# Hybrid decoder layer on eight cores: Q, K and merged heads of the attention stage turned by DMA instead of TensorE

## The chip, the cores and the metric

One Trainium2 chip, all 8 cores. Each core computes half of one sequence of the batch (2048 of 4096 tokens, after a pass over the 2048 earlier ones), with no traffic between cores. The metric is the device time of the slowest core in microseconds (us); lower is better.

## The reference

One layer of a decoder with two parallel token mixers (d_model 1024, batch 4, sequence 4096):

```
h  = rmsnorm(x); z = h @ w_in
A  = retention of rotated q, k (4 heads of 128), v (4 x 256), group norm, silu gate
Bt = dilated causal window attention, 3 head groups, (window, dilation) = (128,1), (512,4), (2048,16),
     4 heads of 128 each; q and k RMS-normed per head, scaled by a gain and rotated;
     groups merged by their softmax denominators
x  = x + w_o( sig(g_A) * (A @ w_ret_out) + sig(g_B) * (Bt @ w_att_out) )
x  = x + w_down( relu(rmsnorm(x) @ w_up)^2 )
x  = x + sig(rmsnorm(x) @ w_ple_gate) * (p @ w_ple_proj)
```

## The kernel before

Stages: retention (about 0 to 320 us of the span), attention (to about 775), the gates and output projections (to about 1035), the MLP (to about 1430), the last gated term. Each engine has a program of its own. For the first three stages every engine walks through one list, `SEQ`, of events `(time, what, index)` sorted by a planned time in us; each engine picks the events that concern it and does them in that order. The planned times only set orders; the true times come from semaphores.

Attention runs over the groups in the order dilation 16, 4, 1 (`GROUPS`). A step takes 128 tokens of one residue class. It projects K (`zk`), V (`zv`) and, for an own step, Q (`zq`): eight matmuls each, TensorE into banks `pz[0]`, `pz[1]` (K and Q items `n` in turn, `n % 2`) and `pz[2]` (V). A step with `own` false has only K and V, of the tokens ahead of the core's own. Dilation 16 has 16 pairs of such a step and an own one, dilation 4 has 4 and 16 own, dilation 1 has 1 and 16 own: 69 steps, 48 of them own, 117 items of K or Q.

What happens to an item that ends at planned time `e`: `sq`, squares with row sums on ScalarE, per head, out of the bank into `tB`; `ab`, the two products of the rotation on VectorE (DVE), out of the bank into `tA` and `tB`, waiting for `sq` (`b_sq`); `ln`, root of the sums, on ScalarE; `add`, their sum on GpSimd (POOL); `sc`, scaling by the root into `qkf` (bf16) on VectorE (K of dilation 16 skips it: `raw_k`, its factor goes into the exponential); `tr`, four 128x128 transposes on TensorE into the bank `pt`, at `e + LAG` with `LAG` 7.0; `cp`, the copy of `pt` into `kst` (ring of 5) or `qT` (ring of 3), on VectorE, or on ScalarE for K of dilation 1. Then for each own step `q`, at `s = e + LAG + 1.6`: `S`, scores (for dilation 1 with a mask added by a matmul); `ex`, exponentials on ScalarE; `mk`, masks, half on POOL and half on VectorE; `U`, the product with the values; `ut`, sums kept in `ut` and carried between groups through the memory `scr_att` (`ut_in`, `mg_in`). For dilation 1, `ob` divides by the denominator, `ob_tr` turns the result by four transposes, `ob_cp` copies it on ScalarE into `oTt` and SP stores it to `scr_o`; `load_oT(tg)` loads 512 tokens of it into `oTg` for the gate stage, the first of them after the last step's rotation tables are done.

Weights: `w_second` brings K, Q, V weights of dilation 4 as three loads of 1 MB, `w_next` 0 those of dilation 1 at the end of the first group, `w_part` eight loads of 0.5 to 1 MB for the gate stage during the third group, `w_g67` and `w_next` 2 the rest at its end (sizes in bf16; the source is float32, cast by POOL's DMA queue). SP's queue carries everything else, the transposes by DMA of the retention stage (`x_dt`, `k_dt`, `q_dt`, `rb_dt`) and of the gate stage (`e_dt`) among them.

## Time and profile before

| what | value |
|---|---|
| runs | 1563.85 us median of 3 (1562.1 to 1567.37) |
| profiled execution | 1561.74 us, span of its slowest core 1560.6 us |
| PE, DVE, ACT, POOL busy | 93%, 45%, 40%, 50% of the span |
| granted TensorE clock, mean by core | 0.986 to 0.991 |
| DMA | 142.65 MB, mean 91 GB/s |
| attention stage, PE busy | 91 to 93% |

The share of busy time is an average over stages; the rows further down are by stage. A "busy" share of a stage divided by its number of steps gives what an engine needs per step. PE's matmuls overlap, so their cost is read from start to start.

### The profile page before, as it was taken

How to read it: one execution, taken by the hardware profiler on the slowest of the kernel's cores; microseconds unless marked ns; L12 is line 12 of the kernel's file. 1: busy time of each engine (PE TensorE's matmuls, PEld its weight loads, DVE VectorE, ACT ScalarE, POOL GpSimd, SP SyncE). 2: the span in 40 equal slices, each digit the busy share in tenths (PEclk: the TensorE clock that was granted, in tenths of full speed). 3: DMA queues.
4: the chain of work that ended last, by engine and by line, in shares of the span. 5: the costliest groups of instructions: out<-in, count | busy, mean ns of one | idle time of the engine just before them, and what ended most of it. 6: DMA issues, size and time to landing. Idle time of an engine off the chain costs nothing.

```text
span 1560.6 us, 27486 instructions; the slowest of 8 cores (1545.2 to 1560.6 us)
## 1 busy us (share of the span) xinstructions
PE 1447.4 (93%) x7671; PEld 734.8 (47%) x7824; DVE 696.8 (45%) x1172; ACT 620.2 (40%) x2102; POOL 778.3 (50%) x801
## 2 busy tenths in 40 slices
PE   4979999889899899999889999998999999999998
PEld 2435544356666555555444444443444444444443
DVE  2635666455656777777622333420320410401444
ACT  3833443267667666677612222222013022022322
POOL 3736777557666777866422222245126035045444
PEclk9999999899999999999999999999999999999999
DMA  7994565713422723547682203298330331201544
GB/s 170 223 200 78 99 132 105 114 43 73 87 66 50 157 75 101 113 111 143 114 136 84 73 18 84 54 149 135 54 55 1 55 54 22 34 14 22 123 119 116
DMA packets 177250, 142.65 MB, mean 91 GB/s; under 512 B 97232, under 2 KB 156496, under 8 KB 177104
## 3 DMA queue, kind: packets, MB, share of 16 engines
q1 hardware_dynamic: 131296, 91.96, 23.5%
q0 software_dynamic: 45808, 48.93, 20.9%
q8 instruction: 69, 1.13, 0.3%
q14 instruction: 77, 0.63, 0.1%
HBM read 150.19 MB, written 19.14 MB: 109 GB/s over the span
## 4 chain that ended last, share of the span: by engine, by line
PE 72%; DMA 8%; issue 6%; DVE 5%; ACT 4%; POOL 3%; SPq 1%; DVEq 0%; ACTq 0%; POOLq 0%
PE pz L794 42%; PE ps L794 21%; DMA sb_actT<-sb_rb 2%; PE pt L799 2%; PE po L794 2%; DMA sb_rtb<-rtabs 2%; DVE sb_tB L1424 1%; DMA sb_actT<-sb_xnE 1%; ACT sb_tB L1235 1%; DVE sb_qkf L1450 1%; POOL sb_kf L1617 1%; PE ps L995 1%; DMA sb_oTg<-scr_o 1%; DMA sb_wb<-w_in 1%; ACT sb_rb L1218 1%
## 5 line engine op out<-in xcount | busy, mean ns | idle before, releaser
L794 PE MATMUL pz<-sb_wb,sb_hT_own 128*128 128x512 bf16 x1611 | 384.2, 381 | 4.6 <-DVE sb_rtB L1346 1.2
L1589 POOL TENSOR_TENSOR sb_aT<-sb_rl 128x512 bf16<-128x512 f32 x128 | 133.3, 1045 | 244.0 <-ACT sb_rl L1152 243.9
L794 PEld LDWEIGHTS pz<-sb_wb,sb_hT_own 128*128 128x128 bf16 x1664 | 177.0, 113 | 138.7 <-issue 4.5
L794 PE MATMUL pz<-sb_actT,sb_wu 128*128 128x512 bf16 x1004 | 223.2, 382 | 5.2 <-ACT sb_rl L1152 4.1
L794 PE MATMUL ps<-sb_wdn,sb_aT 128*128 128x512 bf16 x1002 | 222.5, 379 | 3.2 <-DVE sb_x_t L1519 2.0
L1152 ACT ACTIVATE sb_rl<-pz 128x512 f32<-128x512 f32 x128 | 76.4, 597 | 318.1 <-PE pz L794 306.6
L1704 POOL TENSOR_TENSOR sb_tA<-sb_tA,sb_tB 128x512 f32<-128x512 f32 x85 | 127.6, 1502 | 97.9 <-DVE sb_tB L1424 95.7
L1519 DVE TENSOR_TENSOR sb_x_t<-ps,sb_x_t 128x512 f32<-128x512 f32 x64 | 44.1, 691 | 266.2 <-PE ps L794 266.2
L794 PEld LDWEIGHTS pz<-sb_actT,sb_wu 128*128 128x128 bf16 x1024 | 100.7, 98 | 127.1 <-issue 7.9
L794 PEld LDWEIGHTS ps<-sb_wdn,sb_aT 128*128 128x128 bf16 x1024 | 100.1, 98 | 123.1 <-issue 2.5
L1235 ACT ACTIVATE sb_tB<-pz 128x128 f32<-128x128 f32 x468 | 123.0, 281 | 40.3 <-PE pz L794 38.9
L794 PE MATMUL pz<-sb_wb,sb_hT_pre 128*128 128x512 bf16 x446 | 112.8, 392 | 22.6 <-DVE sb_rtB L1346 11.9
L794 PE MATMUL pz<-sb_hT_own,sb_Wg 128*128 128x512 bf16 x486 | 112.5, 382 | 3.7 <-ACT sb_gr L1295 3.3
L1295 ACT ACTIVATE sb_gr<-pz,sb_bgT 128x512 f32<-128x512 f32 x64 | 43.7, 687 | 163.4 <-PE pz L794 163.4
L1422 DVE TENSOR_TENSOR sb_tA<-pz,sb_cg 128x512 f32<-128x512 f32 x117 | 80.2, 686 | 43.0 <-ACT sb_tB L1235 41.1
L1235 ACT ACTIVATION_READ_ACCUMULATOR sb_tB<-pz 128x1 f32 x468 | 99.1, 212 | 0.0
L1496 DVE TENSOR_TENSOR sb_m<-ps,sb_gr 128x512 f32<-128x512 f32 x63 | 43.2, 691 | 111.8 <-PE ps L794 104.9
L794 PEld LDWEIGHTS pz<-sb_wb,sb_hT_pre 128*128 128x128 bf16 x464 | 55.1, 128 | 62.5 <-issue 32.7
L1424 DVE TENSOR_TENSOR sb_tB<-pz,sb_cg 128x512 f32<-128x512 f32 x117 | 79.6, 680 | 0.0
L794 PEld LDWEIGHTS pz<-sb_hT_own,sb_Wg 128*128 128x128 bf16 x496 | 48.8, 98 | 62.4 <-issue 4.8
L799 PE MATMUL pt<-sb_ident,sb_qkf 128*128 128x128 bf16 x468 | 45.1, 218 | 30.7 <-DVE sb_qkf L1450 23.5
L1519 DVE TENSOR_TENSOR sb_x_own_rows<-ps,sb_x_own_rows 128x512 f32<-128x512 f32 x64 | 44.3, 691 | 58.9 <-PE ps L794 58.9
(197 smaller groups left out, 2171.1 us busy)
## 6 DMA issues: line engine op xcount, KB each, us to landing
sb_wb<-w_in POOLq DMA_DIRECT2D x15, 1024.0 KB, 15.3
sb_tab<-atabs SPq DMA_DIRECT2D x69, 128.0 KB, 3.0
scr_att<-sb_ut SPq DMA_DIRECT2D x32, 264.0 KB, 2.0
sb_xt<-x_pre SPq DMA_DIRECT2D x16, 512.0 KB, 8.6
sb_xt<-x_own SPq DMA_DIRECT2D x16, 512.0 KB, 4.6
sb_wu<-w_up POOLq DMA_DIRECT2D x8, 1024.0 KB, 12.5
sb_wdn<-w_down POOLq DMA_DIRECT2D x8, 1024.0 KB, 17.0
y<-sb_ot SPq DMA_DIRECT2D x16, 512.0 KB, 2.9
```

Source lines behind the costliest of these rows:

```text
L794: ins = pe.matmul(out, l, r, start=(i == 0), stop=(i == n - 1))
L799: ins = pe.transpose(dst[:, off + b * 128:off + (b + 1) * 128], src[:, b * 128:(b + 1) * 128], k.ident[:])
L995: ins = pe.matmul(k.ps[pr][:, c0:c0 + 128], k.kst[(m - 1 + kk) % KR][:, h * 128:(h + 1) * 128], k.qT[i % 3][:, h * 128:(h + 1) * 128], sta ...
L1152: act.activation(out=k.rl1[u % 2][:], in_=k.pz[u % 3][:], func=AF.Relu).then_inc(k.e_rl, 1)
L1235: ins = act.activation(out=k.tB[i % 3][:, hs], in_=k.pz[i % 2][:, hs], func=AF.Square, accum_out=k.ss4[i % 3][:, h:h + 1])
L1295: act.activation(out=k.gr[n % 4][:], in_=k.pz[which][:], func=AF.Sigmoid, bias=k.bgT[:, which * 8 + i % 8:which * 8 + i % 8 + 1]).then_inc ...
L1422: dve.tensor_tensor(out=hv(k.tA[i % 3][:], 4, 128), in0=hv(z, 4, 128), in1=k.cg[i % 4][:, 0:128].unsqueeze(1).to_broadcast([128, 4, 128]), ...
L1424: dve.tensor_tensor(out=k.tB[i % 3][:].rearrange("p (h a f) -> p h a f", h=4, a=2), in0=swap_view(z, 4), in1=halves(k.cg[i % 4][:, 128:256 ...
L1496: dve.tensor_tensor(out=(k.m1, k.m2)[which][:], in0=bank[:], in1=k.gr[n % 4][:], op=ALU.mult).then_inc(k.g_m2, 1)
L1519: dve.tensor_tensor(out=xh, in0=quarters(k.ps[hf][:]), in1=xh, op=ALU.add).then_inc(k.e_x, 1)
L1589: pool.tensor_tensor(out=k.aT[:, j, tg * 512:(tg + 1) * 512], in0=k.rl1[u % 2][:], in1=k.rl1[u % 2][:], op=ALU.mult).then_inc(k.e_aT, 1)
L1704: pool.tensor_tensor(out=out[:], in0=k.tA[i % 3][:], in1=k.tB[i % 3][:], op=ALU.add).then_inc(k.b_add, 1)
```

## The change

1. The `tr` and `cp` events go. SP issues a DMA transpose `dt` from `qkf` straight into `kst` or `qT`, planned at `e + LAG_DT` (5.0). Semaphores `b_kT`, `b_qT` count its landing; `S` waits on them and on no copy.
2. `LAG` is 9.4: scores, value product and what follows are 2.4 planned us later in the order (except those of the last own step).
3. `ab` comes before `sq`: VectorE waits for the projection, ScalarE's squares wait for `ab` and are written back into the bank `pz`, and the bank is free when they are done.
4. `ob_tr` and `ob_cp` go: SP stores `ob` as it is, and `load_oT` turns while loading, by four DMA transposes of 128x512. The first 512 tokens have a tile of their own and are loaded in the middle of group three, the second at the start of the gate stage (`own_in`); the first `x_row` waits for 16 groups of the gate stage.
5. The weight loads `w_second`, `w_third` (the old `w_next` 0) and `w_part` come in blocks of 256 KB (two of eight row blocks by 512 columns), 12, 12 and 24 of them, spread over the steps.

```diff
-LAG = 7.0
+LAG = 9.4
+LAG_DT = 5.0
...
-                if g == 2 and r in (3, 6, 9):
-                    ev += [(at, "w_second", r // 3 - 1)]
+                if g == 2 and 2 <= r < 14:
+                    ev += [(at, "w_second", r - 2)]
                 if g == 0:
-                    ev += [(at + STEP_PRE + (n + 0.5) * STEP_OWN, "w_part", i) for i, n in enumerate((0, 2, 4, 6, 8, 9, 11, 12))]
+                    ev += [(at + STEP_PRE + (0.5 * n + 0.5) * STEP_OWN, "w_part", n) for n in range(24)]
...
-                        s = e + LAG + 1.6
+                        s = e + (LAG if q < 3 * NT - 1 else 7.0) + 1.6
...
-                            ev += [(s - (14.0 if j == 0 else 7.5), "mg_in", j), (s + 4.5, "ob", j), (s + 8.4, "ob_tr", j), (s + 8.8, "ob_cp", j)]
+                            ev += [(s - (14.0 if j == 0 else 7.5), "mg_in", j), (s + 4.5, "ob", j), (s + 7.6, "ob_st", j)]
+                            if j == 5:
+                                ev += [(s + 8.0, "oT_in", 0)]
...
-                ev += [(at + 0.1, "w_next", 0)]
+                ev += [(at + 0.1 + 9.5 * n, "w_third", n) for n in range(12)]
...
-        return [(e + 0.1, "sq", n), (e - 4.5, "tb", n), (e + 0.7, "ab", n), (e + 2.0, "ln", n), (e + 2.9, "add", n),
-                (e + 4.4, "sc", n), (e + LAG, "tr", n), (e + LAG + 0.4, "cp", n)]
+        return [(e + 1.4, "sq", n), (e - 4.5, "tb", n), (e + 0.1, "ab", n), (e + 2.6, "ln", n), (e + 1.7, "add", n),
+                (e + 4.4, "sc", n), (e + LAG_DT, "dt", n)]
...
             if n >= 2:
-                pe.wait_ge(k.b_ab, n - 1)
+                pe.wait_ge(k.b_sq, n - 1)
...
         if what == "S":
             m = step_of(i)
-            pe.wait_ge(k.b_cp, ATT.copy_no[("tr", ATT.steps[m]["nq"])])
+            pe.wait_ge(*k_turned(k, m - 1))
+            pe.wait_ge(*k_turned(k, m))
+            pe.wait_ge(*q_turned(k, i))
...
         if what == "sq":
-            act.wait_ge(k.b_z, i + 1)
+            act.wait_ge(k.b_ab, i + 1)
...
-                ins = act.activation(out=k.tB[i % 3][:, hs], in_=k.pz[i % 2][:, hs], func=AF.Square,
+                ins = act.activation(out=k.pz[i % 2][:, hs], in_=k.pz[i % 2][:, hs], func=AF.Square,
                                      accum_out=k.ss4[i % 3][:, h:h + 1])
...
-            dve.wait_ge(k.b_sq, i + 1)
+            dve.wait_ge(k.b_z, i + 1)
             dve.wait_ge(k.b_cg, i + 1)
...
     def load_oT(tg):
-        if tg >= 1:
+        if tg == 0:
+            for i in range(2):
+                sp.wait_ge(k.m_out[i], 16 * 2)
+        if tg == 1:
+            sp.wait_ge(k.b_cg, ATT.n)
+        if tg >= 2:
             sp.wait_ge(k.g_bz, 16 * tg)
         for i in range(4):
-            sp.dma_start(out=k.oTg[:, :, i * 128:(i + 1) * 128],
-                         in_=k.scr_o[4 * tg + i].rearrange("p (c t) -> p c t", c=4)).then_inc(k.g_oT, 16)
+            sp.dma_start_transpose(out=k.oTg[tg][:, :, i * 128:(i + 1) * 128], in_=k.scr_o[4 * tg + i]).then_inc(k.g_oT[tg], 16)
...
+        if what == "dt":
+            if raw_k(i):
+                sp.wait_ge(k.b_add, i + 1)
+            else:
+                sp.wait_ge(k.b_sc, scaled(i))
+            m = ATT.item_step[i]
+            if i == 0:
+                sp.wait_ge(k.r_o, 2 * NT)
+            if ATT.is_k(i):
+                if m >= KR:
+                    sp.wait_ge(k.b_S, 2 * ATT.reader(m - KR) + 2)
+                sp.dma_start_transpose(out=hv(k.kst[m % KR][:], 4, 128), in_=k.qkf[i % 4][:]).then_inc(k.b_kT[m % KR], 16)
+            else:
+                q = ATT.steps[m]["q"]
+                if q >= 3:
+                    sp.wait_ge(k.b_S, 2 * (q - 3) + 2)
+                sp.dma_start_transpose(out=hv(k.qT[q % 3][:], 4, 128), in_=k.qkf[i % 4][:]).then_inc(k.b_qT[q % 3], 16)
...
-        if what == "ob_cp":
-            sp.wait_ge(k.b_cp, ATT.copy_no[("ob_tr", i)])
-            sp.dma_start(out=k.scr_o[i], in_=k.oTt[i % 2][:]).then_inc(k.m_out[i % 2], 16)
-            if i == 13:
-                sp.wait_ge(k.b_cg, ATT.n)
-                load_oT(0)
+        if what == "ob_st":
+            sp.wait_ge(k.m_ob, i + 1)
+            sp.dma_start(out=k.scr_o[i], in_=k.ob[i % 2][:]).then_inc(k.m_out[i % 2], 16)
```

## Rows read from the trace of the kernel before

**Rows 1.** The page, busy time of each engine over the span.
```profile
PE 1447.4 (93%) x7671; PEld 734.8 (47%) x7824; DVE 696.8 (45%) x1172; ACT 620.2 (40%) x2102; POOL 778.3 (50%) x801
```

**Rows 2.** Busy time by stretch: three attention groups, then the handover to the gates.
```profile
core 6: us, PE busy (x) PEld busy (x) DVE busy (x) ACT busy (x) POOL busy (x), PEclk, DMA share, GB/s
...
349.00:497.00 148.00, 134.93 (x867) 92.61 (x884) 85.63 (x170) 103.26 (x524) 99.81 (x95) 1.00 0.30 70
560.00:620.00 60.00, 55.24 (x379) 32.74 (x385) 47.45 (x90) 37.13 (x185) 46.21 (x41) 1.00 0.26 82
655.00:760.00 105.00, 97.87 (x702) 53.64 (x714) 80.11 (x146) 74.50 (x326) 66.32 (x60) 1.00 0.56 115
...
770.00:800.00 30.00, 20.69 (x108) 9.97 (x108) 7.12 (x15) 7.83 (x12) 5.81 (x6) 0.83 1.14 172
```

**Rows 3.** Chain that ended last, 330 to 800 us: start, length, piece.
```profile
347.85 0.68 DVE sb_tB L1424
...
495.70 0.68 DVE sb_tB L1424
...
567.16 0.68 DVE sb_tB L1424
...
574.33 0.68 DVE sb_tB L1424
...
671.97 1.15 ACT sb_tB L1235 x8
...
760.25 1.14 ACT sb_tB L1235 x8
```

**Rows 4.** Timeline of PE, first group: start, length, line, operation.
```profile
408.29 0.61 PE L995 MATMUL ps<-sb_qT,sb_kst 128*128 128x128 bf16 x8
...
408.73 1.91 PE L794 MATMUL pz<-sb_wb,sb_hT_own 128*128 128x512 bf16 x8
...
410.47 0.39 PE L799 MATMUL pt<-sb_ident,sb_qkf 128*128 128x128 bf16 x4
...
410.70 1.90 PE L794 MATMUL pz<-sb_wb,sb_hT_pre 128*128 128x512 bf16 x7
...
412.89 1.90 PE L794 MATMUL pz<-sb_wb,sb_hT_pre 128*128 128x512 bf16 x8
```

**Rows 5.** Groups by line: transposes of Q and K; busy, mean ns, idle before, releasers.
```profile
L799 PE MATMUL pt<-sb_ident,sb_qkf 128*128 128x128 bf16 x468 | 45.1, 218 | 30.7 <-DVE sb_qkf L1450 23.5 <-ACT sb_oTt L1260 6.7 <-ACT sb_kst L1255 0.4
```

**Rows 6.** Timeline of PE, third group: first mask matmul, then what follows the scores.
```profile
718.23 0.38 PE L990 MATMUL ps<-sb_am,sb_ident 128*128 128x512 bf16 x1
...
719.11 0.39 PE L799 MATMUL pt<-sb_ident,sb_ob 128*128 128x128 bf16 x4
```

**Rows 7.** Groups by line: VectorE's copies of turned rows.
```profile
L1441 DVE COPY sb_kst<-pt 128x512 bf16<-128x512 bf16 x52 | 21.8, 419 | 12.8 <-PE pt L799 12.7
```

**Rows 8.** POOL issuing weight loads: three of 256 KB, then the 1 MB ones grouped.
```profile
761.97 2.17 POOL L1552 DMA_DIRECT2D sb_Wg<-w_in  x3
...
L1552 POOL DMA_DIRECT2D sb_wb<-w_in x15 | 14.1, 943 | 0.0
```

**Rows 9.** DMA queues and issues, 205 to 240 us, SP's issue, then 650 to 755.
```profile
q1 hardware_dynamic: 9404, 4.06, 56.0%
...
sb_qkT<-sb_kf SPq DMA_TRANSPOSE x3, 2.4
...
186.25 1.19 SPq L1887 DMA_TRANSPOSE sb_qkT<-sb_kf  x1
...
q0 software_dynamic: 5488, 5.51, 34.5%
```

**Rows 10.** Chain that ended last: a transpose beside 1 MB loads.
```profile
291.63 10.48 DMA sb_actT<-sb_rb
```

**Rows 11.** Timeline of PE at the handover; in brackets the idle time before.
```profile
774.43 0.38 PE L990 MATMUL ps<-sb_am,sb_ident 128*128 128x512 bf16 x1 [1.65 <-DVE sb_qT L1441]
...
779.31 4.52 PE L794 MATMUL pz<-sb_hT_own,sb_Wg 128*128 128x512 bf16 x15 [3.27 <-ACT sb_gr L1295]
...
788.42 1.86 PE L794 MATMUL ps<-sb_oTg,sb_wao_t 128*128 128x512 bf16 x4 [3.91 <-DMA sb_oTg<-scr_o]
```

138 lines of the change are left out of this document (53 added, 85 removed).

## The prediction

> **What bounds the kernel now.** I read the page first: TensorE (PE) is busy 93% of the span, every other engine 40 to 50% [rows 1]. So only work that PE executes, or a wait that stops PE, can buy time. The table by stages places the change: attention runs from about 320 to 775 us, at full granted clock (1.00), with PE busy 91 to 93% and 7 to 9% idle [rows 2]. The chain that ended last, cut to this stage, gives its periods, since the same piece returns once per period. In the first group (dilation 16; one step over earlier keys and one own step form a pair) it returns every 11.37 us ((495.70 - 347.85)/13); in the second (dilation 4) every 7.17 us; in the third (dilation 1) every 8.03 us ((760.25 - 671.97)/11) [rows 3]. There are 16 pairs, 16 own steps with 4 extra key steps, and 16 own steps with 1 extra.
>
> What is PE doing in a period? The reader should take start-to-start distances, because the length of a matmul overlaps the next one: scores 0.44 us (408.73 - 408.29), a projection of eight matmuls 1.74, four transposes 0.23 (410.70 - 410.47); from 410.70 to 412.89 lie another projection and the value product, which is left with 0.45 [rows 4]. The groups by line show what waits there: the transposes of Q and K had 30.7 us of PE idle in front of them, mostly for the scaled rows from VectorE and for the copy of merged heads on ScalarE; nearly no other matmul of the stage waits [rows 5].
>
> **Ceiling of the gain.** 532 transposes are 133 fours; 133 x 0.23 = 30.6 us of PE slots, plus 30.7 us idle = 61 us.
>
> **Part 1, the transposes leave PE.** Without them PE needs per period: first group 5 x 1.74 + 0.44 + 0.45 = 9.59 us per pair; second 3 x 1.74 + 0.89 = 6.11; third the same, but its scores take 0.88 with the two mask matmuls [rows 6], so 6.55. Now the other engines, busy time per period from the stage table:
> POOL: first group 99.81/148 x 11.37 = 7.7 us, second 46.21/60 x 7.17 = 5.5, third 66.32/105 x 8.03 = 5.1.
> VectorE: 6.6, 5.7 and 6.1; it loses its copies, 0.42 each (3, 2 and 1 per period) [rows 7], so 5.3, 4.8 and 5.7.
> ScalarE: 7.9, 4.4, 5.7, and in the third group also loses its copies of turned rows.
> None is above PE's need yet, but POOL in the second group is at 90% of 6.11.
>
> **Part 2, weights in quarter blocks.** An issue of 256 KB costs POOL 0.72 us (three in 2.17), one of 1 MB about 0.95 [rows 8]. Twelve blocks for three loads in each of the first two groups add 12 x 0.72 - 3 x 0.95 = 5.8 us, 24 for eight in the third add about 10.5. POOL's new load is 8.0 of 9.59 in the first group; in the second, where the blocks really fall within its own 16 steps, 5.5 + 0.54 = 6.06 of 6.11; in the third 5.7 of 6.55. So in the second group POOL is as good as the bound. What the blocks buy is that no transpose can be queued behind a whole megabyte.
>
> **Part 3, squares behind the rotation.** PE's bank is free after rotation plus squares as before, only in the other order: VectorE two times 0.68, ScalarE 1.14. The next user of the bank is two items later, 3.9 us or more, so this hides, even where ScalarE is in the middle of the 2.2 us of exponentials of the first group. It shortens the chain to the scores by about a microsecond, since the addition on POOL no longer waits for the squares. Cost 0; if the cover is gone, up to 0.6 us per pair, 10 us.
>
> **Part 4, the new chain to the scores.** After the Q projection: rotation 1.3, addition 1.3 to 1.6 (in parallel squares and the root), scaling 0.7, DMA transpose 2.4 from issue to landing when alone (128x512, the retention stage) [rows 9], and about 0.5 of handing on: 6.5 us. The new order puts the scores 11.0 planned us behind; in between lie five projections, two value products and one score block, 10.0 us of PE. Slack 3.5 us; if the scaling waits for a rotation on VectorE, 2.1. SP issues two transposes of 1.2 us, a table of 0.4 and one to three transfers of 0.33 per step: 3.1 to 3.8 of 6.1 us. Queued behind a waiting transpose on SP are the next tables and the partial sums; they are issued about 12 us ahead, or read several us later, so I cost that at nothing.
>
> **What a transpose costs under load.** In 205 to 240 us the SP queue moved 4.06 MB in 56% of 35 us = 19.6 us, 2.36 MB of it transposed (three turns each of K and Q, 128 KB, and of input and output rows, 256 KB); the rest at the rate of the second attention group (82 GB/s at 0.26, 315 GB/s) is 5.4 us, so 128 KB transposed take 0.8 us of all 16 engines. A block takes 36.2 us x 0.262/5.51 = 1.7 us [rows 9]. Per period the DMA engines are then busy 3.4 + 2.4 of 9.9 us, 1.9 + 1.6 + 1.3 of 6.5, 4.5 + 1.6 of 7.0. Only the third group comes near full (0.87). A transpose that meets one block should land in 2.4 + 1.7 = 4.1 us, within the slack of 2.1; one that meets two, in 5.8, 1.3 late. The far bound is the transpose of 256 KB that met the 1 MB loads at the end of the retention stage, 10.48 us [rows 10]. I take the near end, because a block is a quarter, and allow 0.3 to 0.45 us a period for collisions and for engines that do not pack perfectly.
>
> The Trainium skill ("VectorE: DVE Perf Modes", The three transpose paths) gives a 128x128 bf16 transpose as 390 ns on TensorE and 1309 ns by DMA, and advises TensorE where PSUM will do. By that figure four blocks would be an estimated 5.2 us, and the sum about 10 us smaller; rows 9 have four blocks in 2.4 us, and rows 4 have four on PE in 0.23, so the trace agrees on the order and not on the size.
>
> **Part 5, merged heads.** The four PE transposes and ScalarE's copy go, the store comes straight from VectorE's rows, and the reload turns them. The first 512 tokens are loaded in the middle of group three; before, they were issued at the end and PE waited. At the handover PE first waited for the last Q (scores at 774.43), then for ScalarE's gates (779.31), then 3.9 us for this load (788.42), and the mean granted clock of 770 to 800 us was 0.83, so that part of it ran at the lower of the two levels (1.2 GHz) [rows 2, 11]. The last 3.9 go. But the last Q and K now travel by DMA beside 3 MB of weights (four quarter loads, then two of 1 MB), so I expect the last scores 2 to 4 us later. Net 3 us gained; bounds -6 (a 10 us landing) to +12 (no wait, full clock). Later reloads cost SP 1.2 us each instead of about 0.6; that of the third 512 tokens has about 8.6 us of gate and retention matmuls before its reader against 4 x 1.2 + 2.4 = 7.2, so 0.
>
> **Sum.** Group one: 16 x (11.37 - 9.9) = 23.5. Group two: 16 x (7.17 - 6.5) = 10.7. Group three: 16 x (8.03 - 7.0) = 16.5. Five extra key steps at about 0.5 = 2.5. Handover 3. Together 56. For the start of the stage, where weights and the end of retention overlap, and the joints between groups, I take back 5: 51 us. The profiled execution took 1561.74 us around a span of 1560.6; 1561.74 - 51 = 1510.7, and as the median of the runs is 2.1 higher, 1513 us.
>
> **The rivals.**
> (a) Another engine's order is the bound. PE's idle was 7 to 9% with no engine over 80% busy, so fixed order already wasted time; for it also speaks POOL at 99% in group two; against it, that the waits fell on the transposes alone. Then the periods are 10.6, 6.9 and 7.5 us: 12.3 + 4.3 + 8.5 + 2 + 2 = 29 saved, 1535 us. 0.19.
> (b) Slower: transposes stuck in the DMA engines behind the blocks, scores waiting in PE's queue. Place: the roughly 36 periods with blocks in flight. The wait recurs about once per 1.6 periods. The change loses its 51 us when each of these periods stops 1.4 us, that is, when the mean landing passes 2.4 + 2.1 + 1.4 x 1.6 = 6.7 us. At the 10.48 us of rows 10 it is (10.48 - 4.5)/1.6 = 3.7 us a period, 135 us, net +84: 1648; at 8 us, 2.2 a period, net +28, 1592. For it: rows 10. Against: blocks of 1.7 us and full use nowhere. 0.07 (the other rivals can't end there).
> (c) No net change: landing about 6.7 us, or the handover giving back. 1564. 0.04.
> (d) More: nearly the whole ceiling, as PE stays at full clock over the handover. 1561.74 - 63 + 2.1 = 1501. 0.12.
> Likeliest, 0.58: 1513, own range 1505 to 1526.
>
> The Trainium skill ("Advanced Engine Details and Errata", X-Bar Transpose) says trn2 transposes are as fast as regular DMAs. By that a 128 KB transpose would load the engines like plain traffic, 0.42 us, and the sum would be 3 us larger; the 0.8 us out of rows 9 disagree.
>
> **Numbers.** Without (b) and (c) 0.89 is left; cutting the ends of (a) and (d), 1498 to 1542 holds 0.8. Two measurements of this kernel tell 0.3% (4.7 us) apart. Faster 0.89, same 0.04, slower 0.07.
>
> **What would show it.** Right: no transposes of PE in the stage; periods near 9.9, 6.5 and 7.0; PE idle below 4% there; transposes landing at 2.4 to 4 us; no 3.9 us wait for the reload. Wrong: PE waiting at the scores for a DMA, above all in group three, and landings beyond 6 us (b); PE waiting for rotations or scaled rows with landings short (a); a handover longer than the 14 us between 774.43 and 788.42.

## The result, and the profile after

The changed kernel takes 1560.3 us (median of 7 runs, six of them between 1558.9 and 1560.8; disturbed runs, one of each kernel here, are left out of the ratio) beside 1568.0 for the kernel before: ratio 0.9954, 95% interval 0.9936 to 0.9973, that is some 7 us faster. Forecast were 1513 us and a gain of 51. The time lies outside the range of 1498 to 1542.

The page of the kernel after, busy time by engine (before: [rows 1]):

```profile
PE 1429.3 (92%) x7292; PEld 707.3 (45%) x7292; DVE 700.3 (45%) x1072; ACT 609.2 (39%) x2069; POOL 800.9 (51%) x835
DMA packets 241695, 157.94 MB, mean 101 GB/s; under 512 B 161680, under 2 KB 220944, under 8 KB 241552
```

TensorE has 18 us less to do and the span is 1 us shorter. So the transposes did leave it, and waits took their place. By stretch (columns as in [rows 2]):

```profile
349.00:497.00 148.00, 138.31 (x792) 92.11 (x791) 83.93 (x141) 112.77 (x568) 116.05 (x112) 1.00 0.56 110
500.00:640.00 140.00, 123.95 (x760) 67.43 (x759) 119.14 (x168) 93.15 (x451) 117.98 (x111) 1.00 0.71 148
640.00:750.00 110.00, 91.57 (x556) 46.76 (x555) 84.76 (x130) 63.81 (x304) 77.84 (x76) 0.95 0.93 151
750.00:800.00 50.00, 33.74 (x166) 15.68 (x164) 17.16 (x30) 14.28 (x45) 16.04 (x18) 0.80 0.81 126
770.00:780.00 10.00, 2.49 (x15) 1.43 (x14) 1.73 (x4) 1.48 (x4) 0.00 (x0) 0.50 1.01 168
```

PE's share rose in the first group, fell to 83% in the third, and in the last row, at the handover, TensorE is nearly idle and at the lower clock. What it waits for, by the waits of PE in 330:490, 500:620, 640:750 and 750:800 (total us, times, longest):

```profile
PE po L1023 <- POOL sb_E L1686: 9.7, 14, 1.0
...
PE po L1023 <- POOL sb_E L1686: 5.2, 6, 1.0
PE pz L807 <- ACT pz L1237: 4.5, 7, 1.0
PE pz L807 <- ACT sb_vaug L1257: 3.6, 3, 1.5
...
PE pz L807 <- ACT pz L1237: 9.8, 7, 2.4
PE ps L998 <- DMA sb_qT<-sb_qkf: 8.5, 3, 6.5
...
PE ps L998 <- DMA sb_qT<-sb_qkf: 11.4, 2, 6.2
```

Group one waits for GpSimd's half of the masks (`sb_E`), group two for the masks, the bank that the squares hold (`pz`) and the copy of V (`sb_vaug`), group three for the bank and for turned Q, the handover mostly for turned Q.

To see what each stretch gained, I read from each core's trace the start of the first projection of each group, of the last projection (`zq` of the last step), and of the first product with `wao_t`. Means of the eight cores of the profiled execution, in us; the forecast column is the kernel before less the terms of the sum (the extra key steps in their groups):

| stretch | before | forecast | after |
|---|---|---|---|
| group one | 187.1 | 163.6 | 174.5 |
| group two | 133.2 | 120.5 | 128.3 |
| group three, to the last projection | 127.8 | 110.8 | 130.1 |
| handover, last projection to `wao_t` | 24.7 | 21.7 | 33.7 |
| from there to PE's end | 762.5 | 762.5 | 763.2 |

The first group gained half of what was forecast, the second four tenths; the third lost 2.3 us and the handover 9. I call these four numbers the stretches below. Two places of the trace show what happened in the last two. First, SP's queue in group three, and PE's scores behind it:

```profile
695.30 6.83 SPq L1822 DMA_TRANSPOSE sb_oTg_t<-scr_o  x4
702.29 1.37 SPq L1903 DMA_TRANSPOSE sb_kst<-sb_qkf  x1
...
706.26 1.92 SPq L1908 DMA_TRANSPOSE sb_qT<-sb_qkf  x1
```

```profile
713.22 0.59 PE L998 MATMUL ps<-sb_am,sb_ident 128*128 128x512 bf16 x1 [6.47 <-DMA sb_qT<-sb_qkf]
```

Then the handover, by the chain that ended last and by PE (before: [rows 11]):

```profile
764.07 12.82 DMA sb_qT<-sb_qkf
```

```profile
767.43 0.58 PE L998 MATMUL ps<-sb_am,sb_ident 128*128 128x512 bf16 x1 [5.18 <-DMA sb_qT<-sb_qkf]
...
777.13 0.58 PE L998 MATMUL ps<-sb_am,sb_ident 128*128 128x512 bf16 x1 [6.24 <-DMA sb_qT<-sb_qkf]
...
781.89 6.33 PE L807 MATMUL pz<-sb_hT_own,sb_Wg 128*128 128x512 bf16 x16 [2.89 <-ACT sb_gr L1287]
...
788.51 1.02 PE L807 MATMUL ps<-sb_oTg_t,sb_wao_t 128*128 128x512 bf16 x4
```

The 3.9 us wait for the reload in [rows 11] is gone, as forecast; 11.4 us for turned Q stand in its place, and 16 gate matmuls take 6.33 us at the lower clock, where 15 took 4.52.

### The profile page after: what moved, and what is told of

Read it like the earlier page. It is cut to its first block, busy times and chain, and to the rows that moved or that the text cites. A ratio compares the mean times of both kernels' runs of the same rounds, so it can differ in the third digit from the quotient of the medians.

```text
span 1559.7 us, 26529 instructions; the slowest of 8 cores (1538.4 to 1559.7 us)
## 1 busy us (share of the span) xinstructions
PE 1429.3 (92%) x7292; PEld 707.3 (45%) x7292; DVE 700.3 (45%) x1072; ACT 609.2 (39%) x2069; POOL 800.9 (51%) x835
## 4 chain that ended last, share of the span: by engine, by line
PE 61%; issue 10%; DMA 10%; DVE 6%; POOL 6%; ACT 4%; SPq 2%; DVEq 0%; POOLq 0%; ACTq 0%
PE pz L807 36%; PE ps L807 20%; DMA sb_actT<-sb_rb 3%; DMA sb_rtb<-rtabs 2%; PE po L807 2%; POOL sb_E L1686 2%; DVE sb_tB L1419 2%; DMA sb_qT<-sb_qkf 2%; ACT pz L1237 2%; DMA sb_actT<-sb_xnE 2%; DVE sb_tA L1417 1%; POOL sb_kf L1597 1%; ACT sb_rb L1222 1%; DMA sb_wb<-w_in 1%; SPq L1875 1%
## 5 line engine op out<-in xcount | busy, mean ns | idle before, releaser
L807 PEld LDWEIGHTS pz<-sb_wb,sb_hT_own 128*128 128x128 bf16 x1664 | 180.9, 113 | 173.0 <-issue 28.0
L1569 POOL TENSOR_TENSOR sb_aT<-sb_rl 128x512 bf16<-128x512 f32 x128 | 133.6, 1047 | 243.5 <-ACT sb_rl L1156 243.5
L1237 ACT ACTIVATE pz<-pz 128x128 f32<-128x128 f32 x468 | 126.2, 274 | 82.2 <-DVE sb_tB L1419 81.8
L807 PEld LDWEIGHTS ps<-sb_wdn,sb_aT 128*128 128x128 bf16 x1024 | 100.1, 98 | 123.1 <-issue 2.5
L1417 DVE TENSOR_TENSOR sb_tA<-pz,sb_cg 128x512 f32<-128x512 f32 x117 | 80.2, 685 | 81.5 <-PE pz L807 47.0
L1430 DVE TENSOR_TENSOR sb_qkf<-sb_tA,sb_rs 128x512 bf16<-128x512 f32 x85 | 92.7, 1090 | 9.9 <-ACT sb_rs L1251 8.4
L1237 ACT ACTIVATION_READ_ACCUMULATOR pz<-pz 128x1 f32 x468 | 91.2, 195 | 0.1
L1419 DVE TENSOR_TENSOR sb_tB<-pz,sb_cg 128x512 f32<-128x512 f32 x117 | 79.3, 678 | 0.0
## 6 DMA issues: line engine op xcount, KB each, us to landing
sb_wu<-w_up POOLq DMA_DIRECT2D x8, 1024.0 KB, 12.7
```

The lines of the kernel that those rows point to most:

```text
L807: ins = pe.matmul(out, l, r, start=(i == 0), stop=(i == n - 1))
L1237: ins = act.activation(out=k.pz[i % 2][:, hs], in_=k.pz[i % 2][:, hs], func=AF.Square, accum_out=k.ss4[i % 3][:, h:h + 1])
L1417: dve.tensor_tensor(out=hv(k.tA[i % 3][:], 4, 128), in0=hv(z, 4, 128), in1=k.cg[i % 4][:, 0:128].unsqueeze(1).to_broadcast([128, 4, 128]), ...
L1419: dve.tensor_tensor(out=k.tB[i % 3][:].rearrange("p (h a f) -> p h a f", h=4, a=2), in0=swap_view(z, 4), in1=halves(k.cg[i % 4][:, 128:256 ...
L1430: dve.tensor_tensor(out=hv(k.qkf[i % 4][:], 4, 128), in0=hv(k.tA[i % 3][:], 4, 128), in1=k.rs4[i % 3][:].unsqueeze(2).to_broadcast([128, 4 ...
L1569: pool.tensor_tensor(out=k.aT[:, j, tg * 512:(tg + 1) * 512], in0=k.rl1[u % 2][:], in1=k.rl1[u % 2][:], op=ALU.mult).then_inc(k.e_aT, 1)
```

## The experiments

Each was run in five rounds, unless said, beside runs of the kernel before; ratios are to the kernel before, with their 95% interval (the changed kernel: 0.9954). 0.001 is 1.6 us.

**1. The reload of merged heads spread out.**

```diff
-                            if j == 5:
-                                ev += [(s + 8.0, "oT_in", 0)]
+                            if 4 <= j < 12 and j % 2 == 0:
+                                ev += [(s + 8.0, "oT_one", j // 2 - 2)]
```

> The changed kernel, with the four transposes that load the first 512 merged tokens in the middle of group three issued one in every second step instead of four at once. Theory R (the reload is what stops group three there): in the changed kernel the four took 6.8 us on SP's queue, the Q transpose behind them landed 6.7 us after its issue, TensorE stood 6.5 us and then ran at the lower clock, 8.5 us for that step. Spread out, that step costs its usual 7.5 us and the kernel takes 7 to 9 us less than the changed one, about 1552 us. Rival V (VectorE's own order of 7.6 us per period bounds group three, the stall only hides slack): at most 2 us less, 1558 us or more. Rival L (every single 128 KB transpose more is too much for the queue): the stall is spread too, 0 to 3 us less.

0.9925 (0.9903 to 0.9948), 1554.5 us. Group three 124.6 us, 5.5 less; the rest unchanged. Theory R: the four transposes in one go were the long step (13.6 to 17.0 us on the eight cores). The gain, 4.5 us by the ratios, is smaller than the 7 to 9 expected.

**2. Value product later in group one.**

```diff
-(s + (4.5 if g else 3.4), "U", q), (s + (5.1 if g else 4.0), "ut", q)]
+(s + (5.5 if q < 14 else 4.5 if g else 3.4), "U", q), (s + (6.1 if q < 14 else 5.1 if g else 4.0), "ut", q)]
```

> The changed kernel, with the value product and the sums of the first 14 own steps of group one planned 1.0 later, which puts the value product of a step behind the next projection of K on TensorE. Theory M (TensorE waits in group one for GpSimd's half of the masks, 1.0 us in each of 15 steps): the wait of 16.5 us at the value product falls below 4, the pair goes from 10.45 to about 9.7 us and the kernel gains 8 to 11 us, about 1550 us. Rival C (a chain of another engine sets the pair's length, so that the wait moves to the next bank or to the scores): pair 10.3 us or more, gain below 3 us, 1557 us or more.

0.9936 (0.9920 to 0.9952), 1555.1 us. Group one 170.9, 3.6 less. The wait for the masks was real, but something close behind it keeps the pair at 10.2 us: between the two expectations, with a total (2.8 us by the ratios) that is rival C's.

**3. The blocks alone, in the kernel before.** The diff is the parts of the change that concern `w_second`, `w_third` and `w_part`, and their counts.

> The kernel before, with nothing of the change but the weights in blocks of 256 KB at the places of the changed kernel (48 blocks for 14 loads). Theory B (the issues, 0.72 us each, delay GpSimd's additions and masks that TensorE waits for): GpSimd has 34 us less 13 more to do, and the kernel is 4 to 12 us slower than before. Rival N (GpSimd has the room in all three groups): within 2 us of before. Rival P (smaller blocks disturb the rest of the traffic less): 2 to 4 us faster.

1.0041 (1.0016 to 1.0066): 6.4 us slower, of which 4.0 in group two (137.2), 0.8 in group three, none in group one. In the profiled execution group one also started 2.7 us later, but that start lies anywhere between 311.8 and 316.3 us in these runs, so it isn't put down to the blocks. By size this is theory B, and a cost the sum had at nothing. Its mechanism is another: TensorE waits for no mask there, only for scaled rows. Two of group two's twenty steps (own and extra) grew, by 1.8 and 1.7 us in the mean of the cores, and in both VectorE's scaling took 2.8 to 2.9 us, where no scaling of the kernel before took over 1.0. VectorE, then TensorE behind it (slowest core):

```profile
539.62 2.88 DVE L1450 TENSOR_TENSOR sb_qkf<-sb_tA,sb_rs 128x512 bf16<-128x512 f32 x1
```

```profile
542.75 0.38 PE L799 MATMUL pt<-sb_ident,sb_qkf 128*128 128x128 bf16 x4 [2.66 <-DVE sb_qkf L1450]
```

GpSimd had issued a block at 538.55 and then multiplied a table (539.32) and added (540.01, 1.26 us) without a pause.

**4. Squares ahead of the rotation again** (and written to `tB`, with the old offsets of the four events).

```diff
-            act.wait_ge(k.b_ab, i + 1)
+            act.wait_ge(k.b_z, i + 1)
...
-                pe.wait_ge(k.b_sq, n - 1)
+                pe.wait_ge(k.b_ab, n - 1)
...
-            dve.wait_ge(k.b_z, i + 1)
+            dve.wait_ge(k.b_sq, i + 1)
```

> The changed kernel with the squares ahead of the rotation again (ScalarE reads the bank first, VectorE's rotation waits for it, the next projection waits for the rotation), offsets of these four events as in the kernel before. Theory Q (squares behind the rotation hold the bank, which TensorE now waits 14.8 us for in all): those waits go, 3 to 8 us faster than the changed kernel, 1552 to 1557 us. Rival S (the other order shortened the chain to the scores by a microsecond and this is needed): addition and scaling come 1 us later, the transposes land later, TensorE waits for them at the scores, 3 to 15 us slower than the changed kernel. In between, within 2 us, the order of the two is worth nothing either way, as the prediction had it.

0.9985 (0.9969 to 1.0001): 4.9 us slower than the changed kernel. But the stretches show two effects of opposite sign: group one 167.5 us (7.0 less), groups two and three 132.9 and 135.5 (4.6 and 5.4 more). Each theory's sign is seen in its groups, and the total alone would have hidden it. The edit does more than turn the squares round, though: with the old offsets it also changes GpSimd's order (see 8).

**5. Retention output weights after the last transpose** (on top of 1).

```diff
-        if what == "w_next" and i == 2:
+        if what == "U" and i == 3 * NT - 1:
             pool.wait_ge(k.b_z, ATT_LAST_Z[2])
             pool.wait_ge(k.b_v, ATT_LAST_V[2])
+            pool.wait_ge(*q_turned(k, 3 * NT - 1))
```

> The kernel of the run with the spread reload, and besides the two 1 MB loads of the retention output weights at the end of group three issued only when the last Q transpose has landed. From the last projection to the first product of the attention output weights the changed kernel takes 33.7 us (mean of the cores), the kernel before 24.7, the one with the spread reload 33.1. Theory W (those two loads make the last transposes land 11 to 13 us after their issue, and TensorE stands and then runs at the lower clock): the last two land in 4 to 7 us, the stretch takes 26 to 28 us and the kernel 5 to 7 us less than with the spread reload alone, about 1548 us. Rival G (the four quarter loads of the gate weights ahead of them are enough for the delay, or SP issues the last Q transpose late whatever the load): the stretch stays above 30 us, gain below 3 us. Rival D (the retention weights now come late and the gate stage waits for them): as much lost behind as gained.

0.9850 (0.9834 to 0.9866), 1541.6 us: 12 us less than 1, the largest step of all. The last two transposes of Q and K land in 3.0 and 4.0 us (means of the cores), not 12.4 and 9.6; the handover takes 22.5 us, now less than before the change. PE of this kernel, to be held against 777.13 and 781.89 above:

```profile
762.96 0.38 PE L998 MATMUL ps<-sb_am,sb_ident 128*128 128x512 bf16 x1
...
766.94 4.92 PE L807 MATMUL pz<-sb_hT_own,sb_Wg 128*128 128x512 bf16 x15 [2.94 <-ACT sb_gr L1287]
```

The last scores have no wait, and the clock is full (0.38 us, not 0.58). The loads come later, and little or nothing behind waits for them (765.0 us to the end, beside 763.9). Theory W, and twice its size, as the lower clock went too.

**6. Weight loads whole again** (in the changed kernel; the reverse of 3).

> The changed kernel with the weight loads whole again (14 loads of 0.5 to 1 MB at their old places, as in the kernel before). Theory H (a transpose queued behind a whole megabyte lands in up to 10.5 us, as in rows 10, so the quarter blocks are what makes the change bearable): groups two and three get 10 to 40 us longer and the kernel is at 1570 to 1600 us. Rival I (blocks in the old kernel cost 6.4 us, mostly GpSimd's 34 more issues, and the large loads only hurt where one meets a transpose, a dozen times by 3 us): the two cancel and the kernel is within 5 us of the changed one.

1.0044 (1.0028 to 1.0061), 1572.6 us: 14 us slower than the changed kernel. Group one 176.0, two 133.6, three 133.2. The worst landing of group two is 12.7 us (mean over the cores of each one's longest), with blocks 5.9. The total is at theory H's lower end; groups two and three together grew by 8.4 us, less than its 10. The blocks are dear, but here they pay.

**7. Without GpSimd's masks.**

```diff
-                    pe.wait_ge((k.b_P0, k.b_P1)[pr], i + 1)
+                    pe.wait_ge(*((k.b_E, 2 * i + 1), (k.b_P1, i + 1))[pr])
```

> The changed kernel without GpSimd's half of the masks: in groups one and two the first two heads of each step are left unmasked (computed wrongly, that part is left out), and the value product of these heads waits for the exponentials alone. GpSimd has 1.34 us less in each of 32 steps. Theory M (what holds groups one and two above TensorE's own need is the wait for GpSimd): group one falls from 174.5 us (mean of the cores) to 160 to 164, group two from 128.5 to 121 to 125, the kernel to 1540 to 1547 us. Rival C (another engine's chain is next: the later value product took only 3.7 us from group one, and with the squares first group one took 167.5): group one stays at 168 or more, group two at 127 or more, the kernel at 1552 us or more.

0.9893 (0.9878 to 0.9909). Group two 122.6 us, 5.7 less: theory M, GpSimd is what bounds it, though not only by late masks, since the scaling there got shorter too (from 1.04 to 0.77 us in the mean). Group one 170.3: rival C. There the wait for the masks is gone whole and only 4.1 us with it; the next wait of TensorE, for the copy of V, is 6.6 us on the slowest core.

**8. Squares first in group one only** (on top of 5): the edit of 4 for items below 48.

> The kernel with the spread reload and the late retention weights, and with the squares ahead of the rotation in group one only (items 0 to 47), behind it in groups two and three. With the squares first throughout, group one took 167.5 us against 174.5, and groups two and three 133.2 and 135.4 against 128.5 and 130.2 (means of the cores). Theory X (in group one a pair has two raw K of which only the addition matters and the bank is what TensorE waits for; in the others the chain to the scores is what counts): the parts add, group one 167 to 168 us, group two 128 to 129, the kernel 6 to 8 us below that with the late retention weights, about 1541 us. Rival Y (what is saved in group one only brings its later loads and tables closer to group two and comes back as waits there): less than 3 us below.

0.9836 (0.9820 to 0.9851), 1539.4 us: 2.2 less than 5, within the intervals, where 6 to 8 were expected; by the total this is rival Y. Group one 167.5 and its pair 9.99 us ((487.6 - 387.7)/10, first projections of one core), group two 128.4 as expected; but group three 125.6, 2.4 more than in 5, and the handover 1.1 more. Of the stage's waits of PE in group one only this is left (325:490):

```profile
PE ps L1007 <- DMA sb_qT<-sb_qkf: 3.1, 7, 0.9
```

The waits for masks are gone although GpSimd does the same work. Its order has changed. With the changed kernel's offsets the addition of Q (`add`, at `e + 1.7`) is planned 0.3 us ahead of the mask of the pair before; with the old ones (`e + 2.9`) it is 0.9 behind. GpSimd, first in the changed kernel, then in this one:

```profile
401.16 1.27 POOL L1682 TENSOR_TENSOR sb_tA<-sb_tA,sb_tB 128x512 f32<-128x512 f32 x1 [0.83 <-DVE sb_tB L1419]
402.40 1.33 POOL L1686 TENSOR_TENSOR sb_E<-sb_E,sb_mskf 128x512 bf16<-128x512 bf16 x1
```

```profile
399.59 1.15 POOL L1695 TENSOR_TENSOR sb_E<-sb_E,sb_mskf 128x512 bf16<-128x512 bf16 x1 [0.71 <-ACT sb_E L1284]
...
401.57 1.27 POOL L1691 TENSOR_TENSOR sb_tA<-sb_tA,sb_tB 128x512 f32<-128x512 f32 x1
```

In the first GpSimd waits for VectorE's product, adds, and only then masks; in the second it masks as soon as the exponentials are there. So the 7.0 us of group one are not the price of the squares' place alone: run 7, which takes the whole wait for the masks away, is worth 4.1 of them. No run moved the addition and left the squares, so how the rest divides is open.

**9. Small tables in group three** (on top of 5).

```diff
-            pool.tensor_tensor(out=k.cg[i % 4][:], in0=k.tab[m % 3][:], in1=gs[:, g * 256:(g + 1) * 256], op=ALU.mult).then_inc(k.b_cg, 1)
+            w = 256 if g else 32
+            pool.tensor_tensor(out=k.cg[i % 4][:, 0:w], in0=k.tab[m % 3][:, 0:w], in1=gs[:, g * 256:g * 256 + w], op=ALU.mult).then_inc(k.b_cg, 1)
```

The theory came from VectorE and GpSimd of run 5; VectorE's timeline, then GpSimd's:

```profile
696.90 0.69 DVE L1417 TENSOR_TENSOR sb_tA<-pz,sb_cg 128x512 f32<-128x512 f32 x1 [0.90 <-PE pz L807]
697.51 0.68 DVE L1419 TENSOR_TENSOR sb_tB<-pz,sb_cg 128x512 f32<-128x512 f32 x1
698.11 3.01 DVE L1430 TENSOR_TENSOR sb_qkf<-sb_tA,sb_rs 128x512 bf16<-128x512 f32 x1
```

```profile
697.84 0.74 POOL L1669 TENSOR_TENSOR sb_cg<-sb_tab,sb_kgs 128x256 f32<-128x256 f32 x1
698.51 0.75 POOL L1532 DMA_DIRECT2D sb_wro_t<-w_ro  x1
699.28 1.28 POOL L1682 TENSOR_TENSOR sb_tA<-sb_tA,sb_tB 128x512 f32<-128x512 f32 x1
700.51 1.19 POOL L1669 TENSOR_TENSOR sb_cg<-sb_tab,sb_qgs 128x256 f32<-128x256 f32 x1
```

The scaling, 0.68 us when undisturbed, lasts through GpSimd's table, issue and addition.

> The kernel with the spread reload and the late retention weights; in group three GpSimd multiplies only 32 of the 256 columns of each rotation table by the gain (the other columns keep older values, so the output is that of other factors, and that work is left out). Theory V (what holds group three at 7.7 us a step is VectorE's scaling of Q and K, 0.68 us when undisturbed, up to 3.1 us while GpSimd works through additions, tables and block issues in a row; with 1.1 us a step less on GpSimd the stretches get shorter): mean of the scaling from 1.2 us to below 0.95, group three from 123.2 us (mean of the cores) to 114 to 119, the kernel 4 to 9 us faster than that one. Rival Z (landings of 4 to 7 us beside the blocks bound it, or ScalarE's squares that hold the bank): group three stays at 121 us or more.

0.9840 (0.9819 to 0.9862), no gain. The scaling fell to 0.71 us in the mean of group three as expected, and group three stayed at 123.6. How, the lengths of its own steps show (us between first projections, to 0.2 us, one core each: the changed kernel, run 5, run 9, and run 16 further down):

```
after  7.3 6.6 6.8 7.6 6.7 8.7 7.9 7.9 7.9 8.7 15.9 6.7 9.1 7.2 7.2
run 5  7.3 6.6 6.7 8.0 6.7 8.7 8.2 7.3 7.9 8.7 7.9 7.9 7.9 8.1 6.9
run 9  7.3 6.6 6.7 11.7 6.7 6.6 6.5 6.6 12.4 6.6 6.6 10.6 6.8 6.6 6.6
run 16 7.3 6.9 6.6 6.6 7.2 6.6 6.7 7.5 6.6 6.5 6.6 6.6 6.6 6.9 6.8
```

In run 5 most steps of the middle are 7.9 us, by the theory VectorE's order. In run 9 most are 6.6, TensorE's own need (6.55 by the forecast), and three stop for a Q that lands late, part of them at the lower clock. The transposes of Q in that group, run 9, from issue to landing:

```profile
DMA to landing us min/median/max: 2.4/3.9/8.5
```

Theory V falls as the sole bound: a faster pace ran into the landings.

**10. Stores of merged heads later** (on top of 8).

```diff
-(s + 4.5, "ob", j), (s + 7.6, "ob_st", j)]
+(s + 4.5, "ob", j), (s + (8.2 if j < 15 else 7.6), "ob_st", j)]
```

> The kernel of the mixed order (squares first in group one, spread reload, late retention weights), and the stores of the merged heads on SP's queue planned 0.6 later, behind the Q transpose of the same step instead of ahead of it. Theory O (at the handover the last Q was scaled at 745.6 but its transpose issued at 751.6, as SP stood 3.5 us at the store for the merged heads of two steps before and then issued two others): the last transpose is issued 3 to 5 us earlier, the stretch from the last projection to the gates falls from 22.5 to 23.6 us (mean of the cores) to 18 to 20, and 3 to 5 us are gained, about 1535 us. Rival K (the last K transpose also waits for the scores of an earlier step, and the loads still in flight delay the landing by what the issue is earlier): less than 1.5 us gained.

0.9812 (0.9790 to 0.9833). The last Q transpose was issued 0.8 us earlier (8.9 behind the last projection, not 9.7), the handover took 22.7 us instead of 23.6. Rival K; the ratio's difference to 8 is within the intervals.

**11. Masks of group two on VectorE** (on top of 10).

```diff
-        if what == "mk":
+        if what == "mk" and i < NT:
             pool.wait_ge(k.b_E, 2 * i + 1)
...
+            if i >= NT:
+                dve.wait_ge(k.b_E, 2 * i + 1)
+                e = hv(k.E[i % 3][:, 0:512], 2, 256)
+                dve.tensor_tensor(out=e, in0=e, in1=mask_of(k, i)[:].unsqueeze(1).to_broadcast([128, 2, 256]), op=ALU.mult).then_inc(k.b_P0, 1)
```

> The kernel with the stores later, and in group two both halves of the masks on VectorE (0.77 us each undisturbed), none on GpSimd. Without GpSimd's masks at all group two took 122.6 us, with them 128. Theory M2 (GpSimd, at the limit of what the period allows in group two, is what binds): group two 122 to 125 us, 3 to 6 us gained. Rival V2 (VectorE, 85% busy in group two, becomes the bound in its place): group two 127 us or more, nothing gained, or up to 8 us lost.

0.9788 (0.9769 to 0.9808), 1535.5 us. Group two 126.6, 1.5 less, group three 124.7: less than M2, since VectorE carries the masks. This has the lowest ratio of the complete kernels, 33 us (2.1%) below the kernel before and 26 below the changed one; runs 10 and 18 lie within its interval.

**12. The last gate weights late too** (on top of 10).

> The kernel with the stores later, and the four 256 KB loads of the last gate weights too issued only when the last Q transpose has landed. Theory F (even four quarter loads make the last transpose land 8.6 to 10.2 us after its issue): it lands in 3 to 5 us and the last scores come 4 to 6 us earlier; the gates then wait for these weights about 8 us, so that the kernel gains 0 to 3 us or loses as much, but the landing tells. Rival T (other traffic, the stores and sums of SP's queue, delays it): the landing stays at 7 us or more and the kernel loses 5 to 8 us.

0.9894 (0.9870 to 0.9917), 13 us slower than 10, far more than expected. The next-to-last Q transpose lands in 2.7 us instead of 7.9, so the four quarter loads were what delayed it (theory F); but TensorE's order has gate products ahead of those scores, they wait for the weights, and the handover takes 33.2 us.

**13. Scores of group three later** (on top of 11).

```diff
-                        s = e + (LAG if q < 3 * NT - 1 else 7.0) + 1.6
+                        s = e + ((LAG if g else 11.4) if q < 3 * NT - 2 else 7.0) + 1.6
```

> The kernel with VectorE's masks in group two, and in group three (all but the last two steps) scores, value products and what follows planned 2.0 later, at 11.4 behind the projection instead of 9.4. Theory T (late landings of Q stop TensorE in group three: 4.2 us in the mean, 7 and more at worst, 2 us beyond what the order forgives): the waits at the scores go, group three from 124.7 us (mean of the cores) to 119 to 121, where VectorE's stretched scaling holds it, and 4 to 6 us are gained. Rival V (VectorE's order of 7.6 us a step alone sets group three): 123 us or more. Rival E (the later scores meet the handover and come back there): group three shorter, the stretch to the gates longer by as much.

0.9828 (0.9804 to 0.9851). 6 us slower than 11: group three 120.4, 4.3 less (theory T), but the handover 32.9, 10.6 more (rival E).

**14. Later scores and small tables** (on top of 13).

> The same with GpSimd's table products of group three cut to 32 of 256 columns (that work left out). Alone, the cut took the scaling from 1.1 to 0.7 us and group three stayed at 123.6 us: ten steps ran at 6.6 us, TensorE's own need, and three stopped for 4 us or more at a Q that landed 7.5 to 10 us after its issue, part of them at the lower clock behind it. Theory TV (two bounds of nearly the same height, so that either alone gives nothing): together group three takes 112 to 116 us, 8 to 11 less than with the larger offset alone. Rival Q2 (the landings grow with the pace, whatever the offset): 120 us or more.

0.9832 (0.9800 to 0.9863); group three 121.3, and the mean landing grew from 4.2 to 5.4 us. Rival Q2: the faster TensorE asks, the later the transposes land.

**15. Loads of the sums left out.** On top of 11 with small tables; the line that issues `mg_in` runs for `j < 2` only.

> The kernel with VectorE's masks in group two and the small table products, and the 14 later loads of the sums of groups one and two (264 KB each) left out in group three, a quarter of what its DMA engines move; the offset is the old 9.4. What is left out: these sums, so the heads are merged wrongly. Theory L (transposes land late because the DMA engines of a core are as good as full in group three, share 1.05 to 1.10 by the profile against 0.7 in group two): mean landing from 4.2 to below 3.5 us, none above 6, group three 112 to 117 us. Rival B (single blocks of 256 KB in front of a transpose make it late, not the mean load): landings as before, group three 120 us or more.

0.9783 (0.9747 to 0.9819); group three 121.0, landings 4.1 in the mean, 8.8 at the longest, one step of 12.3 to 13.7 us on seven of the eight cores, where GpSimd had issued two pairs of blocks just before. Rival B. But the test is weaker than it was meant to be. Summed over the packets of group three, the bytes fell by a sixth and not a quarter (19.9 to 16.7 MB, means of the cores), and the DMA engines' busy share only from 0.94 to 0.88.

**16. No blocks in group three** (on top of 11; three rounds).

```diff
-                load(k.Wg[:, p:p + 2, c * 512:(c + 1) * 512], colw(k.w_in, 7680 + c * 512, 512)[:, p:p + 2, :], k.w_g)
+                pool.memset(k.Wg[:, p:p + 2, c * 512:(c + 1) * 512], 0.0).then_inc(k.w_g, 1)
```

and so for `wro_t` and `wao_t`.

> The kernel with VectorE's masks in group two, and the 24 blocks of gate weights of group three replaced by a fill with zeros of the same tiles by GpSimd at the same places in its order (so the loads are left out and the gates computed with zero weights; only the length of group three is to be read, not the total, as zero weights may change what follows). SP's traffic, the sums included, is as it was. Theory B (single blocks ahead of a transpose make it late, not the mean load, since leaving out a quarter of the load on SP's side changed nothing): landings of 2.4 to 3.2 us, no wait at the scores for Q, and with GpSimd's order of work as it was, group three 117 to 121 us against 124.7. Rival L2 (SP's own traffic, 264 KB sums and stores in the same queue, is what delays): landings above 3.8 us, group three above 122 us.

Group three takes 111.3 us, 13.4 less than with the loads and at the 110.8 of the forecast. Its own steps take 6.8 us in the mean (15 in 102.0, last row of the list under 9), near TensorE's own need of 6.55. Busy times of the stretch (PE 100.58 of 103), and landings of Q:

```profile
622.00:725.00 103.00, 100.58 (x637) 52.03 (x635) 86.38 (x148) 72.34 (x346) 93.02 (x87) 1.00 0.51 119
```

```profile
DMA to landing us min/median/max: 2.4/2.5/4.0
```

GpSimd is 90% busy here, VectorE 84%, and neither costs much. Theory B, beyond its size. The run prices the blocks as a whole. With them went a third of the bytes (19.9 to 13.6 MB), nearly half of the DMA engines' busy share (0.94 to 0.50) and the long scalings (mean from 1.08 to 0.81 us, longest from 3.0 to 1.8), so it doesn't tell these apart from the blocks ahead of a transpose. (The total, ratio 0.9704, isn't to be read, as the gates multiply zeros.)

**17. No blocks and small tables** (three rounds).

> The same fill instead of the loads, and the table products of group three cut to 32 of 256 columns (that work left out too; again only group three is to be read). Theory BV (blocks ahead of transposes and VectorE's stretched scaling are the two bounds): group three at TensorE's own need, 111 to 115 us. Rival S3 (a third order, the bank held until ScalarE's squares are done, comes next): 117 us or more, with TensorE's waits at the projections.

Group three 112.9 us: within the expectation, and no better than 16. The scaling, at 0.81 us in 16, fell only to 0.78, so there was little left for smaller tables to win.

**18. Later scores, tapered** (on top of 11).

```diff
+                        s = e + (LAG if g else min(11.4, 7.0 + 0.85 * (3 * NT - 1 - q))) + 1.6
```

> The kernel with VectorE's masks in group two, the scores of group three planned at 11.4 as in the run with later scores, but the last six steps brought back from 11.4 to 7.0 by 0.85 a step, so that the load of the sums of the last steps is not queued on SP ahead of the last Q transposes while it waits for merged heads. Theory E2 (the 10.6 us lost at the handover in that run came from this order alone): group three 120 to 122 us, from the last projection to the gates' second product 22 to 25 us, 2 to 5 us faster than without the later scores (1535.5), the fastest of the runs. Rival E3 (what the scores give up comes back at the handover anyway): handover 28 us or more, 1537 us or more.

0.9801 (0.9774 to 0.9829), 1536.3 us. The handover is 25.6 us instead of 32.9, so most of run 13's loss was that order; but group three is 123.1, which keeps 1.6 us of the 4.3 gained there, and the handover still takes 3.3 more than in 11. In total nothing is gained.

## Why the prediction was wrong

**Part 1, transposes off TensorE: right.** Once the orders and loads in the way were moved, the periods came near TensorE's need: pairs of 9.99 us in run 8 against 9.59 + 0.3, steps of 6.8 us in the mean in run 16 against 6.55.

**Part 2, blocks at no cost beyond GpSimd's time: wrong in group two.** "POOL is as good as the bound" was seen at 6.06 of 6.11 us and yet costed at 0.39 us a step. Runs 3 and 7 price it: 4.0 us for the blocks in the old order, 5.7 for GpSimd's masks in the new. The forecast counted the issues as GpSimd's own time alone. What it left out is that VectorE's scaling waits while GpSimd works on without a pause: the 4.0 us of run 3 are two such scalings, and in the changed kernel the scaling of group two takes 1.04 us in the mean and 4.0 at the longest, not the 0.7 of the chain in part 4. Forecast 120.5, measured 128.3.

**Part 3, squares at cost 0: wrong in group one, and not by the bank.** The new order with its offsets costs 7.0 us there (run 4) and earns 4.6 and 5.4 in the other two. The bound given for a lost cover, 10 us, was near, but by luck: in group one TensorE of the slowest core never waited for the bank. It waited for the masks (9.7 us), because the offsets put an addition ahead of them on GpSimd (run 8). It did wait for the bank in groups two and three (4.5 and 9.8 us), where the forecast held it covered and the order paid all the same. The forecast took one answer for three groups whose chains differ.

The sum also took 11.37 us, and so the gain of 1.47, for all 16 pairs. The first two took 28.0 us together before and 27.7 after (means of the cores): 2.6 us of group one's shortfall.

**Part 4, the cost of a transpose under load: the step that failed most, in group three.** The mean was near: forecast 4.1 us beside one block, measured 4.3 over the group. The step from there to "within the slack", with 0.3 to 0.45 us a period for collisions, failed. The sum took a landing time for a mean, but TensorE waits for the late ones (6.7 us behind the four reloads in the changed kernel, up to 8.5 in run 9), a stop can be followed by matmuls at the lower clock, and the steps behind such a stop are no shorter for it (6.6 to 9.1 us). Blocks and reload cost group three 18.9 us: 5.5 for the reload in one go (run 1), 13.4 for the blocks (run 16 against 11). The full 16.5 us of the term are there only without them. I had argued from the DMA engines' mean load. For what stands ahead of a transpose speaks run 15, whose one long step falls behind two pairs of blocks, and at the handover runs 5 and 12, where each landing fell as soon as the loads ahead of it were held back. For the blocks inside group three it is not shown against the mean load, since run 15 changed the load little and run 16 halved it.

**Part 5, the handover, net 3 gained: wrong by 12 us, beyond the bound of 6 lost.** The 3.9 us did go. But the landing bound of 10.48 us [rows 10] was there, and I set "2 to 4 us later" against it. The last Q took 12.7 us to land (mean of the cores), the K and Q ahead of it 9.9 and 9.8, and the lower clock came with it. Runs 5 and 12 put it on the loads: 1 MB ones for 10.7 us of the handover.

**SP's own order** was costed at nothing. It did not hold for the four reloads in a row (1.2 us each, one 3.0) ahead of the next K and Q, nor for the store of merged heads ahead of the last Q (0.8 us, run 10). What tables and partial sums cost there, no run shows.

**The rivals.** Rival (b) named this mechanism, transposes behind blocks with scores waiting in TensorE's queue. It asked for a mean landing above 6.7 us to lose everything. As the mean stayed at 4.3 it seemed far off, yet tail, reload and handover took 31 of the 51 us without it. Rival (a), other engines' orders, is the other part: about 7 us in group one and 6 in group two. Both were half true at once, where the prediction gave each a chance of its own and a sum of 51 if neither came.

**The account.** Group one 10.9 us short of its forecast, group two 7.8, group three 19.3, handover 12.0: 50.0. Against it stand the 5 us taken back for joints, of which the start of the stage used 1.7 and the part behind the handover 0.7. By these means the cores of the profiled execution finish 3.9 us earlier than before; the ratio of the runs says 7, with 4 to 10 in its interval, and the difference between the two is not explained.

## What to carry to other kernels

When a producer goes from TensorE to a DMA queue, list every transfer that can stand ahead of it there, at the largest and at the last ones above all, and price the latest landing with the clock that a stop costs, not the mean. Reorder first what nobody waits for: holding back 2 MB of weights for a few microseconds gained 12 us, more than the change itself. Moving an event in a planned order moves it past others too, so compare the order of every engine before and after. And read such a change stage by stage: twice here (squares, later scores) two effects of 4 to 11 us with opposite signs stood behind a smaller total.

## What the runs showed of the hardware

A transpose of 128 KB between SBUF tiles landed in 2.4 us when nothing was ahead of it, in 4.3 in the mean beside blocks of 256 KB in group three, and the last one, beside 1 MB loads of the other queue, in 12.7 (mean of the cores).

VectorE's scaling (two inputs in SBUF, 128x512) took 0.68 us alone and up to 4.0 us beside GpSimd, here in the second group of the changed kernel (min/median/max ns):

```profile
L1430 DVE TENSOR_TENSOR sb_qkf<-sb_tA,sb_rs x33: 672/683/4012, 502.2 to 617.4; 128x512 bf16<-128x512 f32 x33
```

Products that read one input from PSUM (L1417, L1419) stayed at 0.68 beside the same work. The Trainium skill ("SBUF — State Buffer", Who interferes with whom) says that a VectorE instruction with two SBUF inputs contends with a GpSimd instruction that reads SBUF, and one with at most one SBUF input, outside the 2-port modes, does not. This trace agrees on both: 4.0 us against 0.69 at the longest. In the kernel before no scaling took longer than 1.0 us; the blocks alone brought 2.9 into the same order (run 3). What a long scaling costs depends on what waits behind it: 1.8 and 1.7 us in run 3, while in group three run 9 removed them and gained nothing in total.
